# A mixture-of-experts kernel: an expert's output rows are drained within the next expert, and ACT's loop body begins with a silu of one column

## The chip, the cores and the metric

The kernel runs on one core of a Trainium2 chip. The metric is the device time of one execution in microseconds. The core's engines run side by side, each in the order of its own instructions: TensorE (PE) multiplies, VectorE (DVE) and ScalarE (ACT) work on the results, GpSimd (POOL) does almost nothing here, and SyncE (SP) starts the transfers. They are held together by semaphores: an instruction adds to one when it ends, and another engine waits until it has reached a value.

## What is computed

A transformer block with two layers, and then a second block of two layers; 256 tokens of 1024 features. What matters here is the second layer's mixture of eight experts, of which each token uses two:

```python
logits = (t @ w_router).astype(jnp.float32)
top_v, top_i = lax.top_k(logits, TOP_K)
gates = jax.nn.softmax(top_v, axis=-1)
combine = jnp.sum(jax.nn.one_hot(top_i, N_EXPERTS, dtype=jnp.float32) * gates[..., None], axis=1)
out = jnp.zeros_like(t)
for e in range(N_EXPERTS):
    out = out + combine[:, e:e + 1].astype(t.dtype) * swiglu(t, wg[e], wu[e], wd[e])
```

with `swiglu(h, wg, wu, wd) = (silu(h @ wg) * (h @ wu)) @ wd`, 1024 features in and out and 3584 inside.

## The kernel before

**Precision.** Every product of two matrices is made of three matmuls: each operand is split into a high half (a rounded copy, made by ACT) and a low half (the difference, made by DVE), and PE adds high times high, high times low and low times high (`products`, L654 to L656).

**An expert.** Its tokens, at most 128, are gathered into rows (`gather`, L1069). Then 21 units of weights of 2 MB each follow, `NU` = 21: 14 units of gate and up columns (`NGU` = 14) and 7 of down rows. A unit has four quarters of 128x1024, and a quarter is 6 matmuls of 512 columns. Gate and up units fill bank 0 or 1 in turn; the down units add up the expert's output rows, 128 x 1024, in banks 2 and 3. The rows, times each token's share, are split into `y_hi` (ACT) and `y_lo` (DVE). The next expert's `scatter` (L1091) multiplies them with a selection matrix to bring them to their tokens, and DVE adds the result to the residual (`add_scattered`).

**The loop.** Each engine has its own loop over experts 0 to 6 and then the same body once more for expert 7, written out behind the loop. Within the body, ACT's order at step u is: `high(it, u + 1)` (the four copies for the next unit, L1577), the silu of unit u (L1607), and the copy of the turned hidden rows (L1598). DVE's order is: `expert_low(it, u + 1)` (four subtractions, L2206), the product of gate and up (L2226), the low half of the hidden rows (L2231), and at u = 1 and 2 `add_scattered`. PE's order at unit j is: its 24 matmuls, `hidden_transposes` of unit j - 1, and at j = 1 and 2 half of the scatter each. The last step of ACT and DVE (u = 20) already prepares unit 0 of the next expert.

**What holds the order.** The high halves have only four places, `w_hi[0]` to `w_hi[3]`, one for each quarter. So ACT's copy of quarter q of unit u + 1 waits until PE has used quarter q of unit u (L1576):

```python
for q in quarters:
    if reuse:
        act.wait_ge(m["used"], (it * NU + u - 1) * 4 + q + 1)
    act.activation(w_hi[q], quarter(u, q), ACT.Copy).then_inc(m["hi"], 1)
```

where `u` is the unit copied, and DVE's subtraction of that quarter waits for the copy (`hi`), and PE's matmuls for the subtraction (`lo`). At the end of an expert, behind the last step, ACT waits for PE's last matmul of unit 20, drains banks 2 and 3 into `y_hi` (L1616 to L1619), and DVE makes `y_lo` (L2241 to L2246). The scatter waits for both halves of both:

```python
pe.wait_ge(m["tev"], it + 1)
pe.wait_ge(m["yev"], it * 2 + 2)
pe.wait_ge(m["ylo"], it * 2 + 2)
```

For the first expert there are no rows before it; DVE fills `y_hi` and `y_lo` with zeros ahead of the loop (L2259, L2260) and counts both as two drains, so that the scatter adds nothing. The rows of expert 7 are scattered behind the loop (L1170 to L1181). A second pass for experts with more than 128 tokens stands under a branch (`most > CAP`), which isn't taken in the profiled execution.

ACT's functions come in tables. In the trace the loop body loads two: one ahead of the first copy of the body (L1577) and one ahead of the first silu (L1607), seven times each.

Of the kernel before, what the change touches and what calls it, by code (L numbers as in the profile page):

```python
# [215 lines left out]
def build(nc, w, out):  # L216
    ctx = ExitStack()
    with ctx:
# [59 lines left out]
        def tny(n):  # L278
# [50 lines left out]
                   smax=4, sexp=4, p=4, pc=4, hsq=4, y=4, rgs=1, lam1=1, lam2=1, act0=1,  # L329
                   sg=FB, cv0=FB, cv1=FB, cv2=FB, adar=NADA, hh=FB, hl=FB, sgz=1,  # L330
                   yd=4, z0=1, z1=1, z2=1, kk=1, rot=2, dd=8, ee=8, xx=8,
                   wu=0, whi=0, wlo=0, mp=1, mq=1, lb1=1, lb2=1, r1=1, r2=1, rt=1, kq=1, dc=0, ac=0)
        sems = {k: sem("s_" + k) for k in PER}

        ABSENT = {"sq": (7,), "sqa": (7, 8), "rc": (7,), "xn": (7,)}
# [1 line left out]
        def W(eng, name, inst, k=1):  # L337
            inst -= sum(i < inst for i in ABSENT.get(name, ()))
            eng.wait_ge(sems[name], PER[name] * inst + k)
# [311 lines left out]
        def _(pe):  # L651
# [508 lines left out]
            with pe.If(most > CAP):  # L1160
                n = NE * (PASSES - 1)
                with pe.Fori(0, PASSES - 1) as r:
                    with pe.Fori(0, NE) as e:
                        gather(r * NE + e, M2)
                        moe(r * NE + e, M2, False)
                pe.wait_ge(M2["tev"], n + 1)
                pe.wait_ge(M2["yev"], 2 * n + 2)
                pe.wait_ge(M2["ylo"], 2 * n + 2)
                pe.wait_ge(M2["scd"], 4 * n + 1)
            pe.wait_ge(M1["tev"], NE + 1)  # L1170
            pe.wait_ge(M1["scd"], 4 * NE + 1)
# [136 lines left out]
        def _(act):  # L1308
# [261 lines left out]
            def high(it, u, m, full, base, reuse=True, quarters=range(4)):  # L1570

                s = moe_slot[u % MSLOT]
                act.wait_ge(full[s], it * 96 + 32 * (base[s] + u // MSLOT + 1))
# [4 lines that stand above are left out]
# [11 lines left out]
            def gathered(it, m, halves=range(2)):  # L1589
                for b in halves:  # L1590
                    act.wait_ge(m["gat"], it * 2 + b + 1)
                    act.activation(GT_hi[:, 4 * b * CAP:4 * (b + 1) * CAP], bank[4 + b][:, 0:4 * CAP],
                                   ACT.Copy).then_inc(m["gev"], 1)

            def moe(it, m, full, base, ahead):
                def turned(j):
                    act.wait_ge(m["ht"], it * NGU + j + 1)
                    act.activation(HE_hi[:, 2 * j * CAP:2 * (j + 1) * CAP],  # L1598
                                   bank[4 + j % 2][:, 0:2 * CAP], ACT.Copy).then_inc(m["hev"], 1)
                for u in range(NU):  # L1600
                    if u < NU - 1:
                        high(it, u + 1, m, full, base)
                    elif ahead:
                        high(it + 1, 0, m, full, base)
                    if u < NGU:
                        act.wait_ge(m["used"], (it * NU + u + 1) * 4)
                        act.activation(sg[0:CAP, u % 2, :], bank[u % 2][0:CAP, 0:S], ACT.Silu).then_inc(m["silu"], 1)  # L1607
                    if u == 5:
                        act.wait_ge(m["tr"], it + 1)
                        act.activation(slot_share, bank[6][0:CAP, S:S + 1], ACT.Copy)  # L1610
                        act.activation(selT, bank[6][0:CAP, 0:S], ACT.Copy).then_inc(m["tev"], 1)
                    if 0 < u <= NGU:
                        turned(u - 1)
                    if u == NGU + 3 and ahead:
                        gathered(it + 1, m)
                act.wait_ge(m["used"], (it * NU + NU) * 4)  # L1616
                for b in range(2):
                    act.activation(y_hi[:, b * 512:(b + 1) * 512], bank[2 + b][0:CAP, :], ACT.Copy, scale=slot_share)\
                        .then_inc(m["yev"], 1)  # L1619

            gathered(0, M1, range(0, 1))
            high(0, 0, M1, w_full, before_moe, False, range(3, 4))
            gathered(0, M1, range(1, 2))
            G.wait_drained(act, "rp")
            most = act.value_load(cnt_i[0:1, 0:1])
            with act.Fori(0, NE - 1) as e:
                moe(e, M1, w_full, before_moe, True)
            moe(NE - 1, M1, w_full, before_moe, False)
            with act.If(most > CAP):
                with act.Fori(0, PASSES - 1) as r:  # L1630
                    with act.Fori(0, NE) as e:
                        gathered(r * NE + e, M2)
                        high(r * NE + e, 0, M2, w_full2, [0] * MSLOT, False)
                        moe(r * NE + e, M2, w_full2, [0] * MSLOT, False)
                act.wait_ge(M2["ylo"], 2 * NE * (PASSES - 1) + 2)
            for l in range(2):
                if l == 0:
                    sqrt_table()
# [68 lines left out]
        def _(dve):  # L1707
# [494 lines left out]
            def expert_low(it, u, m, quarters=range(4)):  # L2202

                for q in quarters:
                    dve.wait_ge(m["hi"], (it * NU + u) * 4 + q + 1)
                    dve.tensor_tensor(quarter(u, q, ring_r), quarter(u, q),  # L2206
                                      w_hi[q].bitcast(F32), ALU.subtract).then_inc(m["lo"], 1)

            def add_scattered(it, m, groups, banks=(6, 7, 6, 7)):

                for g in groups:
                    dve.wait_ge(m["sc"], it * 4 + g + 1)
                    dve.tensor_tensor(xT[:, 2 * g:2 * g + 2, :],
                                      bank[banks[g]][:, :].rearrange("p (a s) -> p a s", a=2),
                                      xT[:, 2 * g:2 * g + 2, :], ALU.add).then_inc(m["scd"], 1)

            def moe(it, e, m, ahead):
                dve.tensor_copy(share.unsqueeze(2), comb[:, :, bass.ds(e, 1)]).then_inc(m["selc"], 1)
                for u in range(NU):
                    if u < NU - 1:  # L2220
                        expert_low(it, u + 1, m)
                    elif ahead:
                        expert_low(it + 1, 0, m)
                    if u < NGU:
                        dve.wait_ge(m["silu"], it * NGU + u + 1)
                        dve.tensor_tensor(sg[0:CAP, u % 2, :], bank[u % 2][0:CAP, S:2 * S], sg[0:CAP, u % 2, :],  # L2226
                                          ALU.mult).then_inc(m["h"], 1)
                    if 0 < u <= NGU:
                        a = slice(2 * (u - 1) * CAP, 2 * u * CAP)
                        dve.wait_ge(m["hev"], it * NGU + u)  # L2230
                        dve.tensor_tensor(HE_lo[:, a], bank[4 + (u - 1) % 2][:, 0:2 * CAP],  # L2231
                                          HE_hi[:, a].bitcast(F32), ALU.subtract).then_inc(m["hlo"], 1)
                    if u in (1, 2):
                        add_scattered(it, m, range(2 * u - 2, 2 * u))
                    if u == NGU + 1:
                        dve.wait_ge(m["tr"], it + 1)
                        if ahead:
                            select(it + 1, e + 1, None, m)
                    if u == NGU + 3 and ahead:
                        low_tokens(it + 1, m)  # L2240
                for b in range(2):  # L2241
                    a = slice(b * 512, (b + 1) * 512)
                    dve.wait_ge(m["yev"], it * 2 + b + 3)
                    dve.scalar_tensor_tensor(out=y_lo[:, a], in0=bank[2 + b][0:CAP, :], scalar=slot_share,
                                             in1=y_hi[:, a].bitcast(F32), op0=ALU.mult, op1=ALU.subtract)\
                        .then_inc(m["ylo"], 1)  # L2246

            dve.memset(tiny[:, 255:256], 0.0).then_inc(M1["scd"], 1)
            select(0, 0, None, M1)
# [6 lines left out]
            G.wait_drained(dve, "rp")  # L2256
            most = dve.value_load(cnt_i[0:1, 0:1])
            dve.tensor_scalar(selT, const[0:CAP, 0:S], 0.0, None, ALU.mult).then_inc(M1["tev"], 1)
            dve.tensor_scalar(y_hi, const[0:CAP, 0:D], 0.0, None, ALU.mult).then_inc(M1["yev"], 2)  # L2259
            dve.tensor_scalar(y_lo, const[0:CAP, 0:D], 0.0, None, ALU.mult).then_inc(M1["ylo"], 2)  # L2260
            with dve.Fori(0, NE - 1) as e:
                moe(e, e, M1, True)
            moe(NE - 1, NE - 1, M1, False)
            with dve.If(most > CAP):
                dve.wait_ge(M1["tev"], NE + 1)
                dve.wait_ge(M1["yev"], 2 * NE + 2)
                dve.wait_ge(M1["ylo"], 2 * NE + 2)
                dve.sem_inc(M2["scd"], 1)
                dve.sem_inc(M2["tev"], 1)
                dve.sem_inc(M2["yev"], 2)  # L2270
                dve.sem_inc(M2["ylo"], 2)
                with dve.Fori(0, PASSES - 1) as r:
                    with dve.Fori(0, NE) as e:
                        select(r * NE + e, e, r + 1, M2)
                        low_tokens(r * NE + e, M2)
                        expert_low(r * NE + e, 0, M2)
                        moe(r * NE + e, e, M2, False)
            add_scattered(NE, M1, range(4), LAST_BANK)
            low(2)
            G.wait_full(dve, "turn8")  # L2280
# [294 lines left out]
```

## Time and profile before

| what | value |
|---|---|
| median of 3 runs (lowest, highest) | 2388.78 us (2387.42, 2388.85) |
| span of the profiled execution | 2388.5 us |
| PE busy | 2344.2 us, 98% |
| DVE busy | 1949.3 us, 82% |
| ACT busy | 1529.5 us, 64% |
| mean granted clock of PE | 0.993 |
| the eight experts | from about 662 to 1656 us of the span |

The profile is one execution. Its span runs from the first to the last instruction; busy times are shares of it. The chain of work that ended last follows the work back from the last instruction, at each step to what released it. A granted clock of 1.00 is 2.4 GHz, of 0.50 it is 1.2 GHz. In a timeline, "x2" merges two neighbouring instructions into one row, and brackets show the idle time of the engine ahead of it and who ended it.

### The profile page before, as it was taken

To read this page: it belongs to the slowest core of one execution; us is meant where nothing else is said; L and a number is where in the kernel's file an instruction comes from. 1 tells how busy PE (TensorE), PEld (TensorE's weight loads), DVE (VectorE), ACT (ScalarE), POOL (GpSimd) and SP (SyncE) were. 2 spreads that over 40 slices of the span, in tenths; PEclk is the share of its full clock that TensorE was granted. 3 is DMA by queue.
4 is the path that set the end of the run, shared out by engine and by line. 5 is a ranking of instruction groups with operands and counts; after the bars stand their busy time and mean duration, and the time that the engine had idled before them with its cause. 6 is when DMAs were issued, how large, how long until landed. Compare 5 with 4: busy or idle time off the path is not lost.

```text
span 2388.5 us, 39689 instructions
## 1 busy us (share of the span) xinstructions
PE 2344.2 (98%) x14994; PEld 2126.2 (89%) x14994; DVE 1949.3 (82%) x2671; ACT 1529.5 (64%) x2075; POOL 0.8 (0%) x6
## 2 busy tenths in 40 slices
PE   8999999999999999999999999999999999999998
PEld 7999999899988888888888888887999999999998
DVE  6756877986699999989898989997886877886764
ACT  5655443555487888878787878786645553645552
POOL 0000000000000000000000000000000000000000
PEclk9999999999999999999999999999999999999999
DMA  9443778536579998989998999997323668323540
GB/s 377 150 168 141 282 288 350 235 153 271 200 289 357 349 369 335 368 337 367 341 365 339 366 346 359 356 357 301 142 106 142 235 226 333 142 106 142 185 151 19
DMA packets 88271, 623.67 MB, mean 261 GB/s; under 512 B 9764, under 2 KB 11464, under 8 KB 13384
## 3 DMA queue, kind: packets, MB, share of 16 engines
q1 hardware_dynamic: 87600, 621.26, 68.1%
q8 instruction: 94, 1.54, 0.3%
q10 hardware_dynamic: 536, 0.53, 0.1%
q14 instruction: 41, 0.34, 0.0%
HBM read 620.70 MB, written 1.05 MB: 260 GB/s over the span
## 4 chain that ended last, share of the span: by engine, by line
PE 89%; DVE 7%; ACT 2%; issue 1%; DMA 0%; SPq 0%; ACTq 0%; DVEq 0%
PE bank L654 14%; PE bank L656 14%; PE bank L655 14%; PE bank L674 10%; PE bank L678 10%; PE bank L675 10%; PE bank L875 3%; PE bank L874 3%; PE bank L872 3%; DVE ring_r L1738 2%; PE bank L1076 1%; PE bank L1087 1%; PE bank L1246 1%; DVE ring L1723 1%; DVE xn L1762 1%
## 5 line engine op out<-in xcount | busy, mean ns | idle before, releaser
L1738 DVE TENSOR_TENSOR ring_r<-ring,ring_r 128x1024 fp32r<-128x1024 f32 x402 | 489.4, 1222 | 182.6 <-ACT ring_r L1323 182.1
L1323 ACT ACTIVATE ring_r<-ring 128x1024 fp32r<-128x1024 f32 x402 | 423.0, 1056 | 299.8 <-PE bank L678 134.2
L674 PE MATMUL bank<-XH,ring_r 128*128 128x256 f32 x2000 | 493.1, 284 | 2.4 <-DVE ring_r L1738 2.3
L675 PE MATMUL bank<-XH,ring_r 128*128 128x256 f32 x2000 | 490.5, 283 | 0.0
L2206 DVE TENSOR_TENSOR ring_r<-ring,Z_r 128x1024 fp32r<-128x1024 f32 x336 | 408.9, 1224 | 35.3
L2206 DVE TENSOR_TENSOR ring_r<-ring,mhat_r 128x1024 fp32r<-128x1024 f32 x336 | 402.7, 1222 | 30.3 <-ACT mhat_r L1577 21.0
L1577 ACT ACTIVATE Z_r<-ring 128x1024 fp32r<-128x1024 f32 x336 | 355.3, 1061 | 91.3 <-PE bank L656 91.3
L1577 ACT ACTIVATE mhat_r<-ring 128x1024 fp32r<-128x1024 f32 x336 | 355.6, 1063 | 82.4 <-PE bank L656 80.5
L674 PEld LDWEIGHTS bank<-XH,ring_r 128*128 128x128 f32 x2000 | 383.6, 192 | 3.8 <-DVE ring_r L1738 3.4
L675 PEld LDWEIGHTS bank<-XH,ring_r 128*128 128x128 f32 x2000 | 383.8, 192 | 0.1
L655 PE MATMUL bank<-ring_r,xn_r 128*128 128x512 f32 x896 | 349.5, 390 | 0.0
L678 PE MATMUL bank<-xn_r,ring_r 128*128 128x256 f32 x2000 | 280.7, 283 | 0.0
L678 PEld LDWEIGHTS bank<-xn_r,ring_r 128*128 128x128 f32 x2000 | 258.0, 192 | 0.0
L655 PE MATMUL bank<-ring_r,Z_r 128*128 128x512 f32 x512 | 199.4, 389 | 0.0
L655 PEld LDWEIGHTS bank<-ring_r,xn_r 128*128 128x128 f32 x896 | 168.6, 188 | 32.0
L654 PE MATMUL bank<-mhat_r,xn_r 128*128 128x512 f32 x448 | 182.5, 407 | 4.7 <-DVE ring_r L2206 3.0
L656 PE MATMUL bank<-mhat_r,xn_r 128*128 128x512 f32 x448 | 175.3, 391 | 0.0
L656 PE MATMUL bank<-Z_r,xn_r 128*128 128x512 f32 x448 | 174.7, 390 | 0.0
L654 PE MATMUL bank<-Z_r,xn_r 128*128 128x512 f32 x448 | 174.3, 389 | 0.0
L872 PE MATMUL bank<-Z_r,ring_r 128*128 128x256 f32 x528 | 149.4, 283 | 0.0
L874 PE MATMUL bank<-Z_r,ring_r 128*128 128x256 f32 x528 | 149.4, 283 | 0.0
L875 PE MATMUL bank<-Z_r,ring_r 128*128 128x256 f32 x528 | 149.4, 283 | 0.0
(358 smaller groups left out, 3738.8 us busy)
## 6 DMA issues: line engine op xcount, KB each, us to landing
ring<-in_experts SPq DMA_DIRECT2D x336, 1024.0 KB, 6.9
ring<-in_stream SPq DMA_DIRECT2D x245, 1024.0 KB, 7.1
ring<-in_stream SPq DMA_DIRECT2D x8, 512.0 KB, 6.0
xT<-in_xT SPq DMA_DIRECT2D x2, 512.0 KB, 4.6
mhat<-in_memT SPq DMA_DIRECT2D x1, 1024.0 KB, 16.6
swap<-in_early SPq DMA_DIRECT2D x1, 1024.0 KB, 18.6
swap<-in_late SPq DMA_DIRECT2D x1, 1024.0 KB, 10.1
out_T<-xn SPq DMA_DIRECT2D x8, 128.0 KB, 2.0
```

The source lines that it names most:

```text
L654: pe.matmul(dst, a_hi, b_hi, start=first, stop=False)
L655: pe.matmul(dst, a_hi, b_lo, start=False, stop=False)
L656: return pe.matmul(dst, a_lo, b_hi, start=False, stop=last)
L674: pe.matmul(dst, hi[:, a], x_hi(kb), start=(n == 0), stop=False)
L675: pe.matmul(dst, lo[:, a], x_hi(kb), start=False, stop=False)
L678: mm = pe.matmul(dst, hi[:, kb * P:(kb + 1) * P], x_lo(kb), start=False, stop=(n == KB - 1))
L872: pe.matmul(dst, hi[:, a], h_hi[:, f, :], start=(f == 0 and d % 2 == 0), stop=False, skip_group_check=True)
L874: pe.matmul(dst, lo[:, a], h_hi[:, f, :], start=False, stop=False, skip_group_check=True)
L1323: act.activation(wh(Q), raw(Q), ACT.Copy).then_inc(sems["whi"], 1)
L1577: act.activation(w_hi[q], quarter(u, q), ACT.Copy).then_inc(m["hi"], 1)
L1738: dve.tensor_tensor(raw(Q, ring_r), raw(Q), wh(Q).bitcast(F32), ALU.subtract).then_inc(sems["wlo"], 1)
L2206: dve.tensor_tensor(quarter(u, q, ring_r), quarter(u, q), w_hi[q].bitcast(F32), ALU.subtract).then_inc(m["lo"], 1)
```

## The change

The drains of an expert's output rows move from the end of its own body into the next body. ACT's `rows_high` (both banks) stands at step u = 0 behind `high(it, 1)` and ahead of the silu; DVE's `rows_low_half` stands at step u = 0 behind `expert_low(it, 1)` for the first half and at step u = 1 behind `expert_low(it, 2)` for the second half. ACT's body begins with a silu of one column (`early_root`). Ahead of the loop DVE clears the banks 2 and 3 and the share column in place of the zero fills of `y_hi` and `y_lo`, and ACT waits for that (`yz`). The rows of expert 7 are drained behind the branch. PE's body is not changed.

```diff
@@ ACT
+            def rows_high(m):
+                for b in range(2):
+                    act.activation(y_hi[:, b * 512:(b + 1) * 512], bank[2 + b][0:CAP, :], ACT.Copy, scale=slot_share)\
+                        .then_inc(m["yev"], 1)
+
             def moe(it, m, full, base, ahead):
...
+                act.activation(early_root, eps, ACT.Silu)
                 for u in range(NU):
                     if u < NU - 1:
                         high(it, u + 1, m, full, base)
                     elif ahead:
                         high(it + 1, 0, m, full, base)
+                    if u == 0:
+                        rows_high(m)
                     if u < NGU:
...
-                act.wait_ge(m["used"], (it * NU + NU) * 4)
-                for b in range(2):
-                    act.activation(y_hi[:, b * 512:(b + 1) * 512], bank[2 + b][0:CAP, :], ACT.Copy, scale=slot_share)\
-                        .then_inc(m["yev"], 1)
...
+            W(act, "yz", 0)
             with act.Fori(0, NE - 1) as e:
                 moe(e, M1, w_full, before_moe, True)
             moe(NE - 1, M1, w_full, before_moe, False)
             with act.If(most > CAP):
...
+            act.wait_ge(M1["used"], 4 * NU * NE)
+            rows_high(M1)
@@ DVE
+            def rows_low_half(it, b, m):
+                a = slice(b * 512, (b + 1) * 512)
+                dve.wait_ge(m["yev"], it * 2 + b + 1)
+                dve.scalar_tensor_tensor(out=y_lo[:, a], in0=bank[2 + b][0:CAP, :], scalar=slot_share,
+                                         in1=y_hi[:, a].bitcast(F32), op0=ALU.mult, op1=ALU.subtract)\
+                    .then_inc(m["ylo"], 1)
+
             def moe(it, e, m, ahead):
                 dve.tensor_copy(share.unsqueeze(2), comb[:, :, bass.ds(e, 1)]).then_inc(m["selc"], 1)
                 for u in range(NU):
                     if u < NU - 1:
                         expert_low(it, u + 1, m)
                     elif ahead:
                         expert_low(it + 1, 0, m)
+                    if u < 2:
+                        rows_low_half(it, u, m)
                     if u < NGU:
...
-                for b in range(2):
-                    a = slice(b * 512, (b + 1) * 512)
-                    dve.wait_ge(m["yev"], it * 2 + b + 3)
-                    dve.scalar_tensor_tensor(out=y_lo[:, a], in0=bank[2 + b][0:CAP, :], scalar=slot_share,
...
-            dve.tensor_scalar(y_hi, const[0:CAP, 0:D], 0.0, None, ALU.mult).then_inc(M1["yev"], 2)
-            dve.tensor_scalar(y_lo, const[0:CAP, 0:D], 0.0, None, ALU.mult).then_inc(M1["ylo"], 2)
+            dve.memset(slot_share, 0.0)
+            for b in range(2):
+                ins = dve.memset(bank[2 + b][0:CAP, :], 0.0)
+            ins.then_inc(sems["yz"], 1)
...
+            for b in range(2):
+                rows_low_half(NE, b, M1)
             add_scattered(NE, M1, range(4), LAST_BANK)
```

On PE only two waits inside the branch of the second pass are removed; ACT's and DVE's waits and counts in that branch are fitted to the new counting.

## Rows read from the trace of the kernel before

**Rows 1.** Busy time by stretch: us, then each engine's busy us, clock, DMA.

```profile
787.00:911.60 124.60, 124.10 (x587) 102.96 (x586) 114.81 (x124) 101.18 (x121) 0.00 (x0) 1.00 0.93 353
```

**Rows 2.** Chain that ended last, between experts: start us, us, what.

```profile
791.39 1.24 DVE ring_r L2206
...
792.67 0.50 PE bank L654
...
1416.41 0.50 PE bank L654
```

**Rows 3.** Timeline of ACT there: start us, us, line, operation, idle time before.

```profile
786.77 1.06 ACT L1577 ACTIVATE Z_r<-ring 128x1024 fp32r<-128x1024 f32 x1 [0.30 <-PE bank L656]
...
787.74 1.25 ACT L1618 ACTIVATE XH<-bank,tiny 128x512 fp32r<-128x512 f32 x2
...
789.01 1.28 ACT L1577 ACT_TABLE_LOAD   x1
...
790.30 2.01 ACT L1577 ACTIVATE mhat_r<-ring 128x1024 fp32r<-128x1024 f32 x2
...
794.22 1.28 ACT L1607 ACT_TABLE_LOAD   x1
...
795.52 0.39 ACT L1607 ACTIVATE sg<-bank 128x256 f32<-128x256 f32 x1
```

**Rows 4.** Timeline of PE there.

```profile
786.58 0.39 PE L654 MATMUL bank<-mhat_r,xn_r 128*128 128x512 f32 x1
...
791.79 0.39 PE L656 MATMUL bank<-Z_r,xn_r 128*128 128x512 f32 x1
...
798.40 0.36 PE L1101 MATMUL bank<-routeT,XH 128*128 128x256 f32 x1
```

**Rows 5.** Timeline of DVE there.

```profile
789.01 1.40 DVE L2244 SCALAR_TENSOR_TENSOR XH<-bank,tiny,XH 128x512 fp32r<-128x512 f32 x2
...
791.39 2.36 DVE L2206 TENSOR_TENSOR ring_r<-ring,mhat_r 128x1024 fp32r<-128x1024 f32 x2 [0.90 <-ACT mhat_r L1577]
...
795.94 0.42 DVE L2226 TENSOR_TENSOR sg<-bank,sg 128x256 f32<-128x256 f32 x1
```

**Rows 6.** Timeline of the three engines, first expert.

```profile
665.88 0.69 DVE L2260 TENSOR_SCALAR XH<-const 128x1024 fp32r<-128x1024 f32 x1
...
668.01 0.40 PE L654 MATMUL bank<-mhat_r,xn_r 128*128 128x512 f32 x1
...
673.64 0.36 PE L1101 MATMUL bank<-routeT,XH 128*128 128x256 f32 x1
```

**Rows 7.** Timeline of PE, last expert.

```profile
1540.49 0.39 PE L654 MATMUL bank<-mhat_r,xn_r 128*128 128x512 f32 x1
...
1546.08 0.36 PE L1101 MATMUL bank<-routeT,XH 128*128 128x256 f32 x1
```

**Rows 8.** Timeline of the three engines, behind the last expert.

```profile
1655.62 1.27 ACT L1618 ACTIVATE XH<-bank,tiny 128x512 fp32r<-128x512 f32 x2 [4.38 <-PE bank L656]
...
1656.34 1.41 DVE L2244 SCALAR_TENSOR_TENSOR XH<-bank,tiny,XH 128x512 fp32r<-128x512 f32 x2 [3.84 <-ACT XH L1618]
...
1659.06 0.55 PE L1179 MATMUL bank<-routeT,XH 128*128 128x256 f32 x1 [3.48 <-issue]
...
1659.15 1.28 ACT L1339 ACT_TABLE_LOAD   x1 [2.26 <-issue]
...
1660.44 0.20 ACT L1339 ACTIVATE tiny<-const 128x1 f32<-128x1 f32 x1
```

**Rows 9.** Busy time by stretch, as in rows 1: the granted clock.

```profile
650.00:655.00 5.00, 5.00 (x31) 4.88 (x30) 2.31 (x11) 4.00 (x6) 0.00 (x0) 0.66 1.00 416
...
660.00:665.00 5.00, 3.33 (x18) 2.71 (x17) 4.29 (x9) 3.55 (x4) 0.00 (x0) 1.00 0.00 0
...
1655.00:1660.00 5.00, 1.52 (x7) 1.13 (x6) 1.41 (x2) 2.12 (x3) 0.00 (x0) 0.78 0.49 195
...
1660.00:1665.00 5.00, 5.00 (x21) 3.26 (x20) 2.77 (x4) 4.23 (x11) 0.00 (x0) 0.54 0.01 3
```

More of the change, by code:

```diff
@@ L331, in build @@
                    yd=4, z0=1, z1=1, z2=1, kk=1, rot=2, dd=8, ee=8, xx=8,
-                   wu=0, whi=0, wlo=0, mp=1, mq=1, lb1=1, lb2=1, r1=1, r2=1, rt=1, kq=1, dc=0, ac=0)
+                   wu=0, whi=0, wlo=0, mp=1, mq=1, lb1=1, lb2=1, r1=1, r2=1, rt=1, yz=1, kq=1, dc=0, ac=0)
         sems = {k: sem("s_" + k) for k in PER}
@@ L1166, in _ @@
                 pe.wait_ge(M2["tev"], n + 1)
-                pe.wait_ge(M2["yev"], 2 * n + 2)
-                pe.wait_ge(M2["ylo"], 2 * n + 2)
                 pe.wait_ge(M2["scd"], 4 * n + 1)
@@ L1634, in _ @@
                         moe(r * NE + e, M2, w_full2, [0] * MSLOT, False)
-                act.wait_ge(M2["ylo"], 2 * NE * (PASSES - 1) + 2)
+                act.wait_ge(M2["ylo"], 2 * NE * (PASSES - 1))
+                act.wait_ge(M2["used"], 4 * NU * NE * (PASSES - 1))
+            act.wait_ge(M1["used"], 4 * NU * NE)
+            rows_high(M1)
             for l in range(2):
@@ L2240, in moe @@
                         low_tokens(it + 1, m)
-                for b in range(2):
-                    a = slice(b * 512, (b + 1) * 512)
-                    dve.wait_ge(m["yev"], it * 2 + b + 3)
-                    dve.scalar_tensor_tensor(out=y_lo[:, a], in0=bank[2 + b][0:CAP, :], scalar=slot_share,
-                                             in1=y_hi[:, a].bitcast(F32), op0=ALU.mult, op1=ALU.subtract)\
-                        .then_inc(m["ylo"], 1)
             dve.memset(tiny[:, 255:256], 0.0).then_inc(M1["scd"], 1)
@@ L2265, in _ @@
                 dve.wait_ge(M1["tev"], NE + 1)
-                dve.wait_ge(M1["yev"], 2 * NE + 2)
-                dve.wait_ge(M1["ylo"], 2 * NE + 2)
                 dve.sem_inc(M2["scd"], 1)
                 dve.sem_inc(M2["tev"], 1)
-                dve.sem_inc(M2["yev"], 2)
-                dve.sem_inc(M2["ylo"], 2)
                 with dve.Fori(0, PASSES - 1) as r:
```

## The prediction

> **What bounds the kernel now.** I read the busy time by stretch first. In one expert of the loop TensorE (PE) is busy for 124.1 of 124.6 us at a granted clock of 1.00, VectorE (DVE) for 114.8, ScalarE (ACT) for 101.2 [rows 1] (the first of six periods that repeat it). So PE sets the time, and only what makes PE wait or frees it of a wait can count. Second, the chain of work that ended last: between two experts it leaves PE once, by a DVE subtraction at L2206 that releases the first matmul of unit 1 [rows 2]. PE's last matmul of unit 0 starts at 791.79 and the next one could follow 0.23 us later, at 792.02; it starts at 792.67 [rows 2, 4]. The boundary costs PE **0.65 us**, six times in the run (792.67 is the first, 1416.41 the last [rows 2]; the eighth expert, outside the loop, has none).
>
> Third, what makes that subtraction late. ACT ends its last copy of a weight half at 787.83, drains the two row banks (1.25 us), then loads a function table (1.28 us) before the copy for unit 1 at 790.30; a second load of 1.28 us stands ahead of the first silu [rows 3]. Both lie inside the loop body alone.
>
> **What the change removes.** Of each body it takes the two ACT drains and two DVE differences (0.70 us each, 1.40 for two [rows 5]) away from the boundary, and one of the two table loads: with a silu as the body's first operation the set that is loaded there also serves the copies, as it does now behind 794.22 [rows 3]. Added is a silu of one column; the nearest row is a one-column root of 0.20 us [rows 8]. ACT is then ready for unit 1 at 787.83 + 1.28 + 0.20 = 789.31 in place of 790.30, the half is subtracted by 789.31 + 1.06 + 0.02 + 1.24 = 791.63, and PE finds it at 792.02. The boundary's 0.65 us go: 6 x 0.65 = 3.9 us gained.
>
> The Trainium skill, "ScalarE: Activation LUTs", section "What ACT_TABLE_LOAD costs", adds a drain of about 1.38 us to every load of 1.28. Here the copy starts 0.01 us behind the load's end [rows 3], so the row decides; by the page the work below would end 1.38 us later in seven experts, an estimate of 10 us more.
>
> **What it adds: a wait of PE.** PE's program inside the loop isn't changed. Behind unit 1's matmuls it turns the hidden rows of unit 0 and then, in the scatter (L1093 to L1095), waits for both y_lo halves of the expert before. Now these are long there: the scatter starts at 798.40 [rows 4], and unit 1's 24 matmuls of 0.23 us from 792.67, with two transposes, fill the time up to it. After the change the second half is written by DVE in step u = 1, and there it stands behind expert_low(it, 2), the four subtractions for unit 2. The last of these needs ACT's copy of quarter 3 of unit 2, and that copy waits until PE has used quarter 3 of unit 1 (L1576), since w_hi[3] is shared. So **the second half can't be there when PE asks for it**: from PE's last matmul of unit 1 it takes at least 0.19 us (786.58 to 786.77 is such a release [rows 3, 4]), a copy of 1.06, a subtraction of 1.24 [rows 2] and a difference of 0.70, together 3.2 us. PE works in order, so all of unit 2 stands behind this wait; only the transposes go ahead. DVE's queue holds more than this minimum, so I walk it.
>
> Steady expert, on the clock of the boundary at 786.58. DVE's first subtraction for unit 1 starts at 789.31 + 1.06 + 0.02 = 790.39. From there DVE has work without a break: four subtractions, 4.55 us back to back (791.39 to 795.94 [rows 5]), the first difference 0.70, the product of unit 0 0.42, four subtractions 4.55, the second difference 0.70: 10.92 us, so it ends at 801.31. ACT keeps ahead: its copies for unit 1 end about 793.4, the two drains 1.25 later, the silu (0.39 [rows 3]) at 795.0, the first copy for unit 2 at 796.1 against DVE's need at 796.06. The scatter starts at 801.31 + 0.04 = 801.35 instead of 798.40: **2.95 us later**, with the regained 0.65 already in it; PE idles 3.6 us. Six times: 17.7 us.
>
> First expert. ACT must now wait ahead of the loop for DVE's clearing of two banks, which takes the place of the two zero fills (the last starts at 665.88, 0.69 long, so 666.5 [rows 6]). No row shows a memset of a bank; between no time at all (665.3) and 0.69 us each (666.7) I take the price of the fills, the nearest row. The table load sits behind the wait: copy at 666.5 + 0.05 + 1.28 + 0.20 = 668.03, DVE from 669.11, and 10.92 us later 680.03: scatter at 680.07 instead of 673.64, **6.4 us** (5.2 to 6.6 by the two bounds). Of it 2.4 us are a wait ahead of unit 1, whose first matmul is at 668.01 now [rows 6].
>
> Last expert. No table load; ACT follows PE. Quarter 3 of unit 1 is copied from 1540.49 + 0.19 [rows 7] to 1541.74, the drains end at 1543.0, the silu at 1543.4, the first copy for unit 2 at 1544.45, DVE's four subtractions at 1549.1, the difference at 1549.8: scatter at 1549.8 instead of 1546.08, **3.7 us**.
>
> Tail. ACT and DVE now take the branch on the count ahead of the last drain instead of behind it. ACT idles 4.38 us there and DVE 3.84, and the branch with what follows it costs ACT 2.26 [rows 8]; it lies in that idle time. Without that cover it would be 2.3 us. PE's own 3.48 us stay [rows 8]: the last difference ends at 1657.8, ahead of PE's 1659.06. Nothing.
>
> Stalls: 17.7 + 6.4 + 3.7 = **27.8 us**. Every instruction of the walk is taken at its full length; overlaps of 0.05 to 0.1 us between neighbours could take 0.3 us off each expert, so 25 to 29.
>
> **The clock.** Behind PE's 3.48 us of idle at the end of the last expert the granted clock falls to the lower level of 1.2 GHz: 0.78 and 0.54 in two stretches of 5 us, and in 650 to 655, amid small matmuls, it is 0.66; behind 1.67 us of idle (660 to 665) it stays at 1.00, 2.4 GHz [rows 9]. The new waits of 3.6 us are near the first. One fall costs 0.34 x 5 = 1.7 us of full clock in the one row and (0.22 + 0.46) x 5 = 3.4 in the other, less what falls into the idle itself: there the clock was low from about 1657.8, 1.3 us before PE resumed, 0.6 us of loss that hurt nobody. I take 1.4 us for each of eight waits: **11 us**, with 0 and 8 x 2.8 = 22 as bounds. It isn't hidden, since PE is the bound. The Trainium skill ("TensorE: Matmul & The Clock Gate", "What's actually happening") has it that the lower clock is the default and that activity releases the full one, which speaks for the fall; the 1.67 us row shows that not every idle time brings it.
>
> **Sum** against the profiled execution, 2388.5 us of span (median of three 2388.8): 2388.8 + 27.8 + 11 = 2427.6, so 2427.
>
> **Rivals.**
> A. The waits come, the clock holds: 2388.8 + 27.8 = 2416.6. For it: 1.67 us of idle left the clock alone. Against: 3.48 us did not.
> B. The clock falls twice as long, as in 1655 to 1665: 2388.8 + 27.8 + 22 = 2439.
> C. Not slower: DVE's idle time absorbs the differences, and PE's wait at L1095 is satisfied when it comes. Then the boundary's 3.9 us are gained, the first expert's wait ahead of unit 1 (2.4 us) is paid: about 2387, no change that can be told. It decides itself at 797.75 (792.02 + the 5.73 us from 792.67 to 798.40): the second difference would have to end there, 3.6 us ahead of my walk and, by the quarter-3 copy, before its own input exists. A mistake in how I read the order of the two queues is the only way to it.
> D. The change doesn't do what it says: both loads stay, since the compiler puts one in front of the copies again. Then the copy at the boundary starts 1.28 us behind my walk in seven experts, 9 us more: some 2436.
>
> **Chances.** Forecast 0.62, A 0.17, B 0.11, D 0.05, C 0.05. The range runs from A's lower edge to B, 2413 to 2439. About 0.2% (4.8 us) is what a measurement of this kernel tells from no change; slower 0.95, within it 0.04, faster 0.01.
>
> **What would show it.** In the trace after: seven table loads in the loop, all at the silu of one column; no PE wait ahead of unit 1 in experts 2 to 8; eight waits of PE in front of L1101 of 3.5 to 4 us on DVE's second difference; a period of about 129 us instead of 124.7; the granted clock below 1 behind these waits. If PE's idle ahead of the scatter is under 1 us, my reading of the order is wrong; if it is 3.6 us and the time stays under 2418, the clock term is.

## The result, and the profile after

The changed kernel takes 2426.5 us, median of 5 runs (2422.9 to 2433.4), against 2388.9 for the kernel before (5 runs, 2387.4 to 2389.3). The ratio is 1.0157, 95% interval 1.0145 to 1.0170: **1.6% slower**. The profiled execution is one of the shorter ones, 2423.9 us with a span of 2422.0.

Whom PE waited for between 660 and 1650 us, in the kernel after (line waited for: us in total, times, longest):

```profile
PE bank L1101 <- DVE XH L2228: 27.8, 8, 3.6
PE bank L654 <- DVE ring_r L2213: 2.3, 1, 2.3
PE bank L654 <- DVE xn_r L2206: 1.7, 1, 1.7
```

The six waits at the boundary [rows 2] are gone. In their place stands one wait in front of each expert's scatter (L1101), eight in all, on DVE's second difference (L2228), and one of 2.3 us ahead of unit 1 of the first expert. The third line was there before.

The second expert, PE's timeline (start us, us, line, operation, idle time before it in brackets):

```profile
795.70 0.39 PE L654 MATMUL bank<-mhat_r,xn_r 128*128 128x512 f32 x1
...
801.14 0.39 PE L654 MATMUL bank<-mhat_r,xn_r 128*128 128x512 f32 x1
...
806.59 0.38 PE L1087 MATMUL bank<-const,sg 128*128 128x128 f32 x2
...
810.52 0.38 PE L1101 MATMUL bank<-routeT,XH 128*128 128x256 f32 x1 [3.56 <-DVE XH L2228]
...
939.90 0.38 PE L1101 MATMUL bank<-routeT,XH 128*128 128x256 f32 x1 [3.56 <-DVE XH L2228]
...
1067.67 0.40 PE L1101 MATMUL bank<-routeT,XH 128*128 128x256 f32 x1 [3.56 <-DVE XH L2228]
```

Unit 0 starts at 795.70. Unit 1 (801.14) follows it without a gap, where [rows 2] had one. Behind the transposes (806.59) PE stands until 810.52. The last two rows are the same place in the next two experts.

ACT and DVE in the same stretch:

```profile
796.98 1.28 ACT L1604 ACT_TABLE_LOAD   x1
798.27 0.20 ACT L1604 ACTIVATE tiny<-const 128x1 f32<-128x1 f32 x1
798.38 1.99 ACT L1575 ACTIVATE mhat_r<-ring 128x1024 fp32r<-128x1024 f32 x2
...
802.31 1.24 ACT L1596 ACTIVATE XH<-bank,tiny 128x512 fp32r<-128x512 f32 x2
803.45 0.38 ACT L1614 ACTIVATE sg<-bank 128x256 f32<-128x256 f32 x1
```

```profile
799.46 2.36 DVE L2213 TENSOR_TENSOR ring_r<-ring,mhat_r 128x1024 fp32r<-128x1024 f32 x2 [1.16 <-ACT mhat_r L1575]
801.74 2.35 DVE L2213 TENSOR_TENSOR ring_r<-ring,Z_r 128x1024 fp32r<-128x1024 f32 x2
804.01 0.74 DVE L2228 SCALAR_TENSOR_TENSOR XH<-bank,tiny,XH 128x512 fp32r<-128x512 f32 x1
804.67 0.41 DVE L2243 TENSOR_TENSOR sg<-bank,sg 128x256 f32<-128x256 f32 x1
805.00 2.35 DVE L2213 TENSOR_TENSOR ring_r<-ring,mhat_r 128x1024 fp32r<-128x1024 f32 x2
807.27 2.36 DVE L2213 TENSOR_TENSOR ring_r<-ring,Z_r 128x1024 fp32r<-128x1024 f32 x2
809.54 0.75 DVE L2228 SCALAR_TENSOR_TENSOR XH<-bank,tiny,XH 128x512 fp32r<-128x512 f32 x1
```

One load is left, with the silu of one column behind it. DVE then works from 799.46 to 810.29 without idling: four subtractions, the first difference, the product, four subtractions, the second difference. That is the chain of the prediction, 10.83 us long where 10.92 were summed.

The first expert (DVE, ACT, PE) and the eighth (PE):

```profile
662.50 0.49 PE L654 MATMUL bank<-mhat_r,xn_r 128*128 128x512 f32 x1 [1.67 <-DVE xn_r L2206]
...
665.56 1.03 DVE L2272 MEMSET bank<- 128x512 f32 x2
...
666.75 1.28 ACT L1604 ACT_TABLE_LOAD   x1 [5.28 <-DVE bank L2272]
...
670.50 0.50 PE L654 MATMUL bank<-mhat_r,xn_r 128*128 128x512 f32 x1 [2.27 <-DVE ring_r L2213]
...
681.15 0.38 PE L1101 MATMUL bank<-routeT,XH 128*128 128x256 f32 x1 [3.03 <-DVE XH L2228]
...
1584.95 0.36 PE L1101 MATMUL bank<-routeT,XH 128*128 128x256 f32 x1 [3.39 <-DVE XH L2228]
```

The granted clock, in stretches of 10 us that begin inside a wait or just ahead of its end (columns as in [rows 1], the clock third from the end):

```profile
670.00:680.00 10.00, 7.62 (x26) 5.84 (x26) 9.38 (x10) 8.12 (x12) 0.00 (x0) 0.83 0.62 220
...
936.00:946.00 10.00, 6.44 (x34) 5.32 (x33) 7.84 (x10) 4.51 (x7) 0.00 (x0) 1.00 0.71 281
1066.00:1076.00 10.00, 8.33 (x35) 7.10 (x36) 6.25 (x9) 3.25 (x4) 0.00 (x0) 0.83 0.47 192
```

At 1066 the clock is at its lower level of 1.2 GHz for part of the stretch, 0.17 x 10 = 1.7 us of full clock; at 936, behind a wait of the same 3.56 us, it stays at 2.4 GHz. Of the eight scatters six have such a fall behind them, all but those at 939.90 and 1584.95. The period, from the start of one expert's scatter to the next, shows what that is worth: 939.90 - 810.52 = 129.38 us with a fall and 1067.67 - 939.90 = 127.77 without one, 1.6 us apart. Before, the period was 124.75, from 798.40 [rows 4] to this row of the kernel before:

```profile
923.15 0.36 PE L1101 MATMUL bank<-routeT,XH 128*128 128x256 f32 x1
```

### The profile page after: what moved, and what is told of

The parts are those of the page before. It is cut to its first block, busy times and chain, and to the rows that moved or that the text cites. A ratio compares the mean times of both kernels' runs of the same rounds, so it can differ in the third digit from the quotient of the medians.

```text
span 2422.0 us, 39695 instructions
## 1 busy us (share of the span) xinstructions
PE 2351.2 (97%) x14994; PEld 2131.1 (88%) x14994; DVE 1955.7 (81%) x2674; ACT 1521.7 (63%) x2078; POOL 0.8 (0%) x6
## 4 chain that ended last, share of the span: by engine, by line
PE 86%; DVE 8%; issue 3%; ACT 2%; DMA 0%; DVEq 0%; SPq 0%; ACTq 0%
PE bank L654 13%; PE bank L656 13%; PE bank L655 13%; PE bank L674 9%; PE bank L678 9%; PE bank L675 9%; PE bank L875 2%; PE bank L874 2%; PE bank L872 2%; DVE ring_r L1745 2%; DVE ring_r L2213 1%; PE bank L1076 1%; PE bank L1087 1%; PE bank L1244 1%; DVE ring L1730 1%
## 5 line engine op out<-in xcount | busy, mean ns | idle before, releaser
L654 PE MATMUL bank<-mhat_r,xn_r 128*128 128x512 f32 x448 | 185.9, 415 | 3.9 <-DVE ring_r L2213 2.3
L656 PE MATMUL bank<-mhat_r,xn_r 128*128 128x512 f32 x448 | 178.9, 399 | 0.0
```

Of the source, the lines that this page charges most:

```text
L654: pe.matmul(dst, a_hi, b_hi, start=first, stop=False)
L656: return pe.matmul(dst, a_lo, b_hi, start=False, stop=last)
```

## The experiments

The theory: PE waits for the second difference because of its place in DVE's queue, and the falls of the clock behind the waits cost some us more. The rivals are named with each run. All ratios are to the kernel before, whose median in the two groups of runs is 2389.2.

**1. PE waits for each half of `y_lo` where it needs it** (`e1_split_wait`).

```diff
                 pe.wait_ge(m["yev"], it * 2 + 2)
-                pe.wait_ge(m["ylo"], it * 2 + 2)
                 for g in groups:
+                    if g % 2 == 0:
+                        pe.wait_ge(m["ylo"], it * 2 + 1 + g // 2)
```

> The changed kernel with one edit on PE: the scatter waits for the first half of y_lo ahead of its groups 0 and 1 (behind unit 1) and for the second half only ahead of groups 2 and 3 (behind unit 2). Theory (PE waits in front of the scatter for the second difference, which stands behind DVE's subtractions for unit 2): that wait of 3.4 to 3.6 us goes in all eight experts and the falls of the clock with it. What remains is the boundary's gain of 6 x 0.65 = 3.9 us and the first expert's wait ahead of unit 1, 2.3 to 2.4 us: 2388.8 - 3.9 + 2.4 = 2387, within 0.2% of the kernel before. Rival (the drains within the expert make ACT or DVE late, wherever PE waits for them): the waits come back in front of unit 2 or 3 and the time stays above 2410.

Measured: 2387.1 us, ratio 0.9989 (0.9980 to 0.9998). Only PE's program is different from the changed kernel's, ACT and DVE do the same work in the same order, and the 39 us are gone. PE's timeline, two scatters:

```profile
802.18 0.36 PE L1102 MATMUL bank<-routeT,XH 128*128 128x256 f32 x1
...
926.13 0.36 PE L1102 MATMUL bank<-routeT,XH 128*128 128x256 f32 x1
```

There is no idle time ahead of them; the period is 123.95 us, 0.80 under the kernel before. So the boundary's gain is real, and the rival falls: the drains within the next expert make PE wait nowhere in the loop.

**2. PE kept busy during the wait** (`e2_busy_in_wait`).

The twelve matmuls stand ahead of the scatter's own waits; the first added line waits for additions of the expert before, which are long over.

```diff
             def scatter(it, m, groups):
 
+                if groups[0] == 0:
+                    pe.wait_ge(m["scd"], it * 4 + 1)
+                    for k in range(12):
+                        pe.matmul(bank[6][0:CAP, :], GT_hi[:, 0:CAP], GT_hi[:, 0:512], start=True, stop=True)
                 pe.wait_ge(m["tev"], it + 1)
```

> The changed kernel with 12 matmuls of 512 columns into bank 6 (2.7 us at full clock), whose result is not used, ahead of PE's wait in the scatter, in all eight experts. The wait itself stays. Theory (the falls of the granted clock behind the waits cost some 11 us by themselves): PE idles under 1 us, the granted clock stays at 1.00 behind the scatters, the second difference comes when it came before, and the time falls to about 2388.8 + 28 = 2417. Rival (all of the loss is the wait, the low clock falls on time in which PE would wait anyway): 2427 or a little more, and less scatter between runs at most.

Measured: 2418.6 us (2415.6 to 2422.0), ratio 1.0119 (1.0102 to 1.0136), 7.9 us under the changed kernel although PE does 96 matmuls more. PE's timeline at its start, at two scatters and at the last, and the clock:

```profile
662.66 0.49 PE L654 MATMUL bank<-mhat_r,xn_r 128*128 128x512 f32 x1 [1.66 <-DVE xn_r L2210]
...
805.21 2.99 PE L1096 MATMUL bank<-xn_r 128*128 128x512 f32 x12
809.02 0.36 PE L1105 MATMUL bank<-routeT,XH 128*128 128x256 f32 x1 [0.82 <-DVE XH L2232]
...
936.78 0.36 PE L1105 MATMUL bank<-routeT,XH 128*128 128x256 f32 x1 [0.82 <-DVE XH L2232]
...
1575.40 0.35 PE L1105 MATMUL bank<-routeT,XH 128*128 128x256 f32 x1 [0.65 <-DVE XH L2232]
```

```profile
1060.00:1070.00 10.00, 9.18 (x46) 7.44 (x45) 7.85 (x11) 4.52 (x7) 0.00 (x0) 1.00 0.75 299
1070.00:1080.00 10.00, 10.00 (x52) 8.36 (x51) 9.59 (x11) 7.84 (x11) 0.00 (x0) 1.00 0.66 230
```

The scatter starts as late as before, the clock holds behind all eight scatters, and the period is 127.76 us, the one that the changed kernel has where its clock didn't fall. The clock's share of the loss is 7.9 us by the medians (of four runs and five), where the rival gave it none and the prediction 11. The two traces give a little more: from unit 0 of the first expert to the last scatter run 2 takes 1575.40 - 662.66 = 912.74 us and the changed kernel 1584.95 - 662.50 = 922.45, 9.7 more, six falls of 1.6.

**3. The silu alone** (`e3_silu_alone`: the kernel before, with one line).

```diff
+                act.activation(early_root, eps, ACT.Silu)
                 for u in range(NU):
```

> The kernel before with the silu of one column alone at the head of ACT's loop body. Theory (at the boundary a table load stands between the drains and the copies for unit 1 in any case, the second load was hidden behind DVE): one load instead of two, but the copy for unit 1 starts 0.2 us later, so PE's wait at the boundary grows from 0.65 to 0.85 us: +1.2 us, 2390, no change that can be told. Rival (the second load is what the boundary waits for): 3.9 us gained, 2385.

Measured: 2390.5 us, ratio 0.9999 (0.9990 to 1.0008): no change. ACT and PE at the boundary:

```profile
789.15 1.28 ACT L1600 ACT_TABLE_LOAD   x1
790.45 0.20 ACT L1600 ACTIVATE tiny<-const 128x1 f32<-128x1 f32 x1
790.55 1.99 ACT L1577 ACTIVATE mhat_r<-ring 128x1024 fp32r<-128x1024 f32 x2
```

```profile
792.91 0.50 PE L654 MATMUL bank<-mhat_r,xn_r 128*128 128x512 f32 x1 [0.59 <-DVE ring_r L2207]
```

PE's idle time there grew from 0.50 to 0.59 us and not by 0.20, since the small silu overlaps with the copy behind it (790.45 + 0.20 ends after 790.55). The load that went was hidden.

**4. The rows alone** (`e4_rows_alone`: the changed kernel without the silu).

```diff
-                act.activation(early_root, eps, ACT.Silu)
                 for u in range(NU):
```

> The changed kernel without the silu of one column. Theory: two loads again in each of the seven loop bodies, one ahead of the copies for unit 1 and one ahead of the silu of unit 0, behind the two drains. There ACT has no slack left: the silu ends about 1.1 us later, the copies for unit 2 with it, and DVE's subtractions for unit 2 and the second difference follow by about 1.1 us. PE's waits grow from 3.6 to 4.7 us in seven experts: about 8 us more than the changed kernel, 2435. Rival (the second load hides as it did in the kernel before): 2427, waits of 3.6 us.

Measured: 2437.7 us, ratio 1.0203 (1.0189 to 1.0217), 11 us above the changed kernel. ACT has its second load behind the drains, and PE's wait has grown to match:

```profile
802.82 1.28 ACT L1613 ACT_TABLE_LOAD   x1
804.11 0.38 ACT L1613 ACTIVATE sg<-bank 128x256 f32<-128x256 f32 x1
```

```profile
811.01 0.58 PE L1101 MATMUL bank<-routeT,XH 128*128 128x256 f32 x1 [4.80 <-DVE XH L2227]
```

The same load that cost nothing in the order before costs 1.24 us of PE's time here (4.80 against 3.56), because the silu, and DVE's product behind it, now lie on the chain to the scatter. In the first expert the wait grows by 0.30 only (3.33 against 3.03), and the eighth has no second load. So the waits are 6 x 1.24 + 0.30 = 7.7 of the 11 us. The rest is the clock: it falls behind all eight scatters, and its mean over the profiled execution is 0.985 against 0.990.

**5. The clearing waited for later** (`e5_split_and_late_clear`: run 1, and ACT's wait for the cleared banks in front of its first drain).

```diff
             def rows_high(m):
+                W(act, "yz", 0)
...
-            W(act, "yz", 0)
             with act.Fori(0, NE - 1) as e:
```

> As e1_split_wait, and ACT waits for DVE's clearing of the two banks only in front of the first drain, not ahead of the loop. Theory (the first expert pays 2.3 us ahead of unit 1, plus some 1.7 us of low clock behind it, because the table load and the copies stand behind that wait): the gap ahead of unit 1 in the first expert goes, the time falls by 2.3 to 4 us below e1_split_wait, to about 2384, 0.2% under the kernel before. Rival (the first expert's start is set by DVE, whose subtractions for unit 1 come when they come): the same as e1_split_wait, 2387.

Measured: **2381.9 us, ratio 0.9973 (0.9963 to 0.9982)**, faster than both kernels. The table load has moved into time in which ACT waited for PE (timeline of ACT, first expert):

```profile
660.39 1.28 ACT L1606 ACT_TABLE_LOAD   x1
661.68 0.20 ACT L1606 ACTIVATE tiny<-const 128x1 f32<-128x1 f32 x1
663.05 1.06 ACT L1576 ACTIVATE mhat_r<-ring 128x1024 fp32r<-128x1024 f32 x1 [1.17 <-PE bank L656]
```

From unit 0's start to the scatter the first expert takes 11.1 us instead of 15.3 in run 1, 4.2 less. Of these 2.3 are PE's wait ahead of unit 1; most of the rest is the clock, which in run 1 falls behind that wait and here doesn't (0.83 against 1.00 from 671 to 681). Not all of the gain on the kernel before is made by the edits: up to the last scatter the trace shows 4.9 us of the 7.3 (878.78 against 883.66 from unit 0 of the first expert); the rest lies outside, where the edits change next to nothing, and was not followed up.

**6. Both halves early** (`e6_both_halves_early`: PE as in the changed kernel).

```diff
-                    if u < 2:
-                        rows_low_half(it, u, m)
+                    if u == 0:
+                        for b in range(2):
+                            rows_low_half(it, b, m)
```

> The changed kernel with PE as it is, but DVE makes both halves of y_lo at step u = 0, behind its subtractions for unit 1. Theory (only the place of the second difference in DVE's queue matters): it ends about 5 us earlier in the steady experts, ahead of PE's arrival at the scatter, and PE doesn't wait; some 2387, like e1_split_wait. Rival (DVE's own load decides): the subtractions for unit 2 come 0.7 us later and PE waits in front of unit 2, 2390 or more.

Measured: 2386.8 us, ratio 0.9987 (0.9978 to 0.9996). DVE makes the pair ahead of its subtractions for unit 2, and PE doesn't wait:

```profile
799.32 1.41 DVE L2228 SCALAR_TENSOR_TENSOR XH<-bank,tiny,XH 128x512 fp32r<-128x512 f32 x2
```

```profile
802.03 0.36 PE L1101 MATMUL bank<-routeT,XH 128*128 128x256 f32 x1
```

Same work, same wait on PE, one instruction five places further ahead in DVE's queue (in front of the product of unit 0 and the four subtractions): the loss is gone. Runs 1 and 6 remove it from the two ends of the same wait.

**7. The later wait alone** (`e7_late_clear_alone`: the edit of run 5 on the changed kernel).

> The changed kernel with the wait for the cleared banks in front of the first drain instead of ahead of the loop; the scatter's wait for both halves stays. Theory: seven experts are as in the changed kernel (waits of 3.4 to 3.6 us), in the first the gap ahead of unit 1 (2.3 us) goes and the wait ahead of the scatter becomes like the others. About 2.3 to 4 us under the changed kernel, 2423, within the spread of its runs; the trace decides. Rival: the gap ahead of unit 1 stays at 2.3 us.

Measured: 2422.7 us, ratio 1.0138 (1.0122 to 1.0153). The gap ahead of unit 1 of the first expert is gone; the wait at its scatter is 3.67 us, like the others:

```profile
676.17 0.38 PE L1101 MATMUL bank<-routeT,XH 128*128 128x256 f32 x1 [3.67 <-DVE XH L2228]
```

**8. Run 5 without the silu** (`e8_best_without_silu`).

> e5_split_and_late_clear without the silu of one column, so that each loop body loads two tables again. Theory (the second load only matters where PE waits for DVE's chain; here the product of unit 0 ends about 1.1 us later, still ahead of PE's transposes): the same time as e5_split_and_late_clear within 2 us, no PE gap at the boundary. Rival (the silu is what the boundary gains): 0.65 us or more per expert come back, 2388 or more.

Measured: 2389.3 us, ratio 1.0008 (0.9999 to 1.0017). **My expectation fell**: 7.4 us over run 5, about what the rival named, though not for its reason. There is no gap at the boundary. PE waits three units later, for DVE's subtraction (DVE's start on unit 2, then PE):

```profile
796.75 2.36 DVE L2213 TENSOR_TENSOR ring_r<-ring,mhat_r 128x1024 fp32r<-128x1024 f32 x2 [0.52 <-ACT mhat_r L1576]
...
811.48 0.50 PE L654 MATMUL bank<-mhat_r,xn_r 128*128 128x512 f32 x1 [0.43 <-DVE ring_r L2213]
```

That is the start of unit 4; with a smaller delay ahead of unit 3 the period is 124.93 us against run 5's 123.95, seven times 1 us. I had asked only whether the product of unit 0 comes in time for PE's transposes. It does, but it stands in DVE's queue, and DVE then works without a break from its subtractions for unit 2 through the second difference and four additions of the scatter. In run 5 DVE starts the subtractions for unit 2 at 794.72 and those for unit 4 at 808.18, so the first of unit 4 is done about 1.2 us later, and PE starts unit 4 at 809.74:

```profile
794.72 2.35 DVE L2214 TENSOR_TENSOR ring_r<-ring,mhat_r 128x1024 fp32r<-128x1024 f32 x2
...
808.18 2.35 DVE L2214 TENSOR_TENSOR ring_r<-ring,mhat_r 128x1024 fp32r<-128x1024 f32 x2
```

```profile
809.74 0.48 PE L654 MATMUL bank<-mhat_r,xn_r 128*128 128x512 f32 x1
```

0.3 us of slack is all there is, and with the second load DVE's subtractions for unit 2 start 1.2 us later (796.75 - 786.22 = 10.53 us behind unit 0's start, against 794.72 - 785.42 = 9.30 in run 5). This is read from the two traces; that unloading DVE at this place would take the waits away was not tried.

## Why the prediction was right

The forecast of 2427 stands beside 2426.5, and the mechanism is the one forecast: a wait of PE for the second difference, with the clock falling behind it. That the two times agree to 0.5 us is partly luck, since the runs lie 10.5 us apart and the errors of two terms cancel. In the traces, from unit 0 of the first expert to the last scatter, the kernel takes 922.45 us where it took 1546.08 [rows 7] - 662.42 = 883.66: 38.8 us more, the sum of the forecast's 27.8 and 11. But 29.1 of them are the delays of the scatters (7.4 + 6 x 3.0 + 3.6) and 9.7 the falls behind six scatters. The two profiled executions as wholes lie only 33.5 us apart, because behind the last scatter the changed kernel's is 5.4 us shorter; there the granted clock differs from execution to execution (over 20 us around the last rows' scatter 0.83 before and 1.00 after).

Point by point:

**The boundary.** The forecast was 0.65 us for each of six. Without the new wait, the period is 0.80 us shorter (run 1): 4.8 us where 3.9 were summed. The 0.15 more is in unit 1 itself, which I had not counted: behind the wait it took 798.27 - 792.67 = 5.60 us up to the transposes, without it 806.59 - 801.14 = 5.45.

**The steady wait.** From unit 0's start to the scatter the second expert took 798.40 - 786.58 = 11.82 us before and takes 14.82 now: 3.00 us later, 2.95 forecast. PE idles 3.56 us, 3.6 forecast. Run 6 shows that it is the place of the second difference, run 1 that it is PE's wait for it.

**The first expert.** The two memsets of banks took 1.03 us, and end at 666.59 where I had put 666.5: the price of the fills was the right row to take. PE's wait ahead of unit 1 is 2.27 us, 2.4 forecast. But the scatter comes 7.4 us later (18.65 us behind unit 0's start against 11.22), not 6.4: the clock falls behind PE's wait ahead of unit 1 also, inside unit 1 (0.83 from 670 to 680), and holds up ACT's copies for unit 2, which wait for PE. I had priced no fall there.

**The last expert.** 14.65 us from unit 0's start against 11.03: 3.6 us, 3.7 forecast. PE's wait is 3.39 us here and 3.03 in the first expert; the forecast's signs had 3.5 to 4 for all eight.

**The tail.** Forecast at nothing. PE's idle time behind the last expert is 3.12 us where it was 3.48 [rows 8], in the other runs 3.3 to 4.0. No loss; what sets it wasn't looked into.

**The clock.** The mis-sized term: 1.4 us for each of eight waits, 11 us; run 2 measures 7.9 by the medians and 9.7 in the traces. A fall costs 1.6 us here, but not every wait brings one: of the eight waits at the scatters six did in the profiled execution. The changed kernel's five runs, 10.5 us apart, are ordered by the clock: from the shortest to the longest their mean granted clock falls from 0.991 by 0.990, 0.989 and 0.988 to 0.986. That can't be put down to the new waits alone: 25 runs of the kernel before, in the second group, spread as far (2384.7 to 2395.1, 0.995 to 0.991). The Trainium skill ("TensorE: Matmul & The Clock Gate", section "What's actually happening") has the lower clock as what idleness returns to. The runs agree in run 2, where 2.99 us of matmuls nobody needs are faster than waiting; which of two equal waits brings a fall, they don't tell.

**The table loads.** They went as forecast, seven fewer, and the remaining one comes 0.01 us ahead of the next operation (796.98 + 1.28 and 798.27). The drain of some 1.38 us that the Trainium skill ("ScalarE: Activation LUTs", "What ACT_TABLE_LOAD costs") adds to each switch of tables isn't there. By it, an estimate of 2.95 + 1.38, the scatter would have come some 4.3 us later than before; it came 3.00 later.

**The sum.** The 2426.5 - 2387.1 = 39.4 us between the changed kernel and run 1 are the waits at the scatters and the low clock behind them; run 1 keeps the boundary's 4.8 us of gain and the first expert's 4.1 of loss (15.34 us from unit 0's start to the scatter against 11.22). The rival that ended on the other side (C: the wait is satisfied when PE comes, about 2387) is what runs 1 and 6 make of the kernel, at 2387.1 and 2386.8: its price was right. The point from which it decides was not put to a test: in run 6 the second difference ends at 800.73, 1.3 us ahead of the scatter, well on one side of it. Rival D (both loads stay, 2436) is what run 4 makes of it: 2437.7.

## What to carry to other kernels

When work moves from one engine's idle place into another's loop, look for the consumer's wait and count what stands ahead of the producer in its queue, the steps that wait for the consumer itself above all: here a difference of 0.7 us stood behind a subtraction whose input PE released last, and a wait that had always been satisfied became 3.6 us. A wait for the whole of something can often be split: waiting for each half where it is used turned 1.6% of loss into 0.1% of gain, and with the start mended into 0.3%. And slack is to be read along the whole chain, not at the next consumer: a hidden table load became 1 us per expert three units later.

## What the runs showed that I had not expected

Six waits of the same 3.56 us in the same place had the clock fall behind five and not behind the one at 936. In the first expert it fell behind 2.27 us of idle time, while behind 1.67 us (660 to 665, [rows 9]) it held, in the kernel after too. Nor is it the same waits each time: the last expert's wait of 3.39 us brought no fall in the changed kernel's trace and one in run 4's (0.83 from 1594 to 1604). Runs of one kernel lie 0.4% apart, the kernel before included, in the order of their mean clock, so a difference of that size between two such kernels needs several runs, or periods of the trace in which the clock holds in both.
